# RWKV steps: unpadded values and right sides, 64-column products for each head, and diagonal blocks copied by ScalarE

### What is the reference?

```python
def wkv7_scan(r, w, k, v, kk, a, reverse):
    def step(state, inp):
        r_t, w_t, k_t, v_t, kk_t, a_t = inp
        sa = jnp.einsum('bhij,bhj->bhi', state, -kk_t)
        state = (state * w_t[..., None, :]
                 + sa[..., :, None] * (kk_t * a_t)[..., None, :]
                 + v_t[..., :, None] * k_t[..., None, :])
        y_t = jnp.einsum('bhij,bhj->bhi', state, r_t)
        return state, y_t
    S, B, H, N = r.shape
    state0 = jnp.zeros((B, H, N, N), jnp.float32)
    _, ys = lax.scan(step, state0, (r, w, k, v, kk, a), reverse=reverse)
    return ys
```

### What does the change do?

V and R0 hold 64 columns for each head, without zeros. The products for r and u write the two column halves of their block apart, y is computed in two halves of 64 partitions each, and the update ds uses one product for both heads' values in place of two. The additions to Y come ahead of those to the state, and the wait for TOK comes behind y. The diagonal 64x64 blocks, from which the inverse is begun, are copied out of PSUM by ScalarE, unmasked; the mask of pairs, now with its sign, is applied in place to both X and Z at once, by GpSimd for three groups and by VectorE for the last. The masking of the keys waits for the copies, and that of the last group comes after its inverse is begun.

```diff
+    c[:, a:a + HB] = -1.0 * ((r // 2 == q // 2) & (r > q))
+    c[:, a + HB:a + 2 * HB] = -1.0 * ((r // 2 == q // 2) & (r < q))
     a, n = RWM["ident_half"]
     c[:, a:a + HB] = r == q
...
-    V = [c(2 * CT * 2 * P).rearrange("p (d a e n) -> p d a e n", d=2, a=CT, e=2) for _ in range(2)]
+    V = [c(2 * CT * P).rearrange("p (d a n) -> p d a n", d=2, a=CT) for _ in range(2)]
...
-    R0 = e(2 * CT * 2 * P).rearrange("p (d a e n) -> p d a e n", d=2, a=CT, e=2)
+    R0 = e(2 * CT * P).rearrange("p (d a n) -> p d a n", d=2, a=CT)
...
-    def begin_inverse(eng, g, d, k, last, sem_):
-
-        src = (LL[g], BM[g])[(k + d) % 2]
-        dst = (X, Z)[k][g]
-        for o in HALF:
-            ins = eng.tensor_tensor(dst[o], src[o, :, o], b3(pair[o, HB * k:HB * (k + 1)]), ALU.mult)
-            if last and o is HALF[1]:
-                ins.then_inc(sem_, 1)
+    pairs_of_both = pair.rearrange("p (k n) -> p k n", k=2).unsqueeze(2).to_broadcast([P, 2, CT, HB])
+
+    def block_source(g, k, o):
+
+        d, par = g // 2, g % 2
+        at = 2048 * par + (1536 if (k + d) % 2 == 0 else 0)
+        step = P if (k + d) % 2 == 0 else 256
+        return F[o, at:at + CT * step].rearrange("p (a n) -> p a n", a=CT)[:, :, o]
...
-                    vt = vt_dram[bass.ds(chunks[d], 1), :, :].rearrange("o p (a e n) -> (o p) a e n", e=2, n=64)
-                    for par in range(2):
-                        sp.dma_start(V[c][:, d, :, par, 64 * par:64 * par + 64], vt[:, :, par, :]
-                                     ).then_inc(loaded[c], 16)
-
-            sp.wait_ge(cleared, 2)
+                    vt = vt_dram[bass.ds(chunks[d], 1), :, :].rearrange("o p n -> (o p) n")
+                    sp.dma_start(V[c][:, d].rearrange("p a n -> p (a n)"), vt).then_inc(loaded[c], 16)
...
                         pe.wait_ge(a_cp, s * 4 + (g - 1))
+                        pe.wait_ge(k_cp, s * 4 + (g - 1))
+                        pe.wait_ge(raw, s * 4 + (g - 1))
                     for p in range(CT):
...
                     last.then_inc(a_mm, 1)
-                pe.wait_ge(a_cp, s * 4 + 4)
+                pe.wait_ge(k_cp, s * 4 + 3)
+                pe.wait_ge(raw, s * 4 + 3)
                 for n, b in enumerate(JOINS):
                     for g, (d, par) in enumerate(groups):
-                        if n == 0 and g < 3:
-                            pe.wait_ge(init, s * 3 + (g + 1))
-                        elif n == 0:
-                            pe.wait_ge(init_last, s * 2 + 2)
+                        if n == 0:
+                            pe.wait_ge(a_cp, s * 4 + (g + 1))
+                            if g < 3:
+                                pe.wait_ge(init, s * 3 + (g + 1))
+                            else:
+                                pe.wait_ge(init_last, s + 1)
...
                         last.then_inc(p_mm, 1)
+                    if n == 0:
+                        pe.wait_ge(k_cp, s * 4 + 4)
                     for g, (d, par) in enumerate(groups):
...
                 for d, p in pairs:
 
                     r = F[:, 2048 + 512 * d + P * p:2048 + 512 * d + P * (p + 1)]
-                    nc.tensor.matmul(r, lhsT=inp[:, d, p, 0, :], rhs=sm[:, 3 * d + p, :], start=True, stop=False)
-                    for par in range(2):
-                        last = nc.tensor.matmul(r, lhsT=KM[2 * d + par][:, p, 0:P], rhs=v[:, d, p, par, :],
-                                                start=False, stop=par == 1)
+                    nc.tensor.matmul(r, lhsT=inp[:, d, p, 0, :], rhs=sm[:, 3 * d + p, :], start=True, stop=True)
+                    for q in HALF:
+                        last = nc.tensor.matmul(r[:, q], lhsT=KM[2 * d + (q is HALF[1])][:, p, 0:P], rhs=v[:, d, p, q],
+                                                start=False, stop=True, skip_group_check=True)
                     if p == CT - 1:
                         last.then_inc(r_mm, 1)
...
                     u = F[:, 3072 + 512 * d + P * p:3072 + 512 * d + P * (p + 1)]
-                    for par in range(2):
-                        last = nc.tensor.matmul(u, lhsT=INV[2 * d + par][:, p, :], rhs=R0[:, d, p, par, :],
-                                                start=par == 0, stop=par == 1)
+                    for q in HALF:
+                        last = nc.tensor.matmul(u[:, q], lhsT=INV[2 * d + (q is HALF[1])][:, p, :], rhs=R0[:, d, p, q],
+                                                start=True, stop=True)
                     if p == CT - 1:
                         last.then_inc(u_mm, 1)
                 def begin_y(d, p):
 
                     y = F[:, 2048 + 512 * d + P * p:2048 + 512 * d + P * (p + 1)]
-                    nc.tensor.matmul(y, lhsT=sm[:, 3 * d + p, :], rhs=inp[:, d, p, 1, :], start=True, stop=False)
-                    nc.tensor.matmul(y, lhsT=v[:, d, p, 0, :], rhs=KM[2 * d][:, p, P:2 * P], start=False, stop=False)
+                    for q in HALF:
+                        nc.tensor.matmul(y[q, :], lhsT=sm[:, 3 * d + p, q], rhs=inp[:, d, p, 1, :],
+                                         start=True, stop=True)
+                    for par, q in enumerate(HALF):
+                        nc.tensor.matmul(y[q, :], lhsT=v[:, d, p, q], rhs=KM[2 * d + par][:, p, P:2 * P],
+                                         start=False, stop=True, skip_group_check=True)
                     return y
 
 
                 begun = {d: begin_y(d, 0) for d in range(2)}
-                pe.wait_ge(t_cp, s + 1)
                 for d, p in pairs:
                     if p == 0:
                         pe.wait_ge(u_cp, s * 2 + (d + 1))
                     y = begin_y(d, p) if p else begun[d]
-                    for par in range(2):
-                        o, h = 64 * par, 64 * (2 * p + par)
-                        nc.tensor.matmul(y[o:o + 64, :], lhsT=U[:, d, h:h + 64],
-                                         rhs=BM[2 * d + par][:, p, P:2 * P], start=False, stop=False,
-                                         skip_group_check=True)
-                    last = nc.tensor.matmul(y, lhsT=v[:, d, p, 1, :], rhs=KM[2 * d + 1][:, p, P:2 * P],
-                                            start=False, stop=True)
+                    for par, q in enumerate(HALF):
+                        h = 64 * (2 * p + par)
+                        last = nc.tensor.matmul(y[q, :], lhsT=U[:, d, h:h + 64], rhs=BM[2 * d + par][:, p, P:2 * P],
+                                                start=False, stop=True, skip_group_check=True)
                 last.then_inc(y_mm, 1)
+                pe.wait_ge(t_cp, s + 1)
                 for d, p in pairs:
                     ds = F[:, 3072 + 512 * d + P * p:3072 + 512 * d + P * (p + 1)]
                     nc.tensor.matmul(ds, lhsT=TOK[:, 3 * d + p, :], rhs=U[:, d, P * p:P * (p + 1)],
                                      start=True, stop=False)
-                    for par in range(2):
-                        last = nc.tensor.matmul(ds, lhsT=TOK[:, 6 + 3 * d + p, :], rhs=v[:, d, p, par, :],
-                                                start=False, stop=par == 1)
+                    last = nc.tensor.matmul(ds, lhsT=TOK[:, 6 + 3 * d + p, :], rhs=v[:, d, p, :],
+                                            start=False, stop=True)
                 last.then_inc(s_mm, 1)
...
                 if first:
-                    act.wait_ge(zero, 5)
+                    act.wait_ge(zero, 4)
+                else:
+                    act.wait_ge(u_mm, s * 2)
+                for g in range(4):
+                    act.wait_ge(a_mm, s * 4 + (g + 1))
+                    k = groups[g][0]
+                    for o in HALF:
+                        last = nc.scalar.activation((X, Z)[k][g][o], block_source(g, k, o), ACT.Copy)
+                    last.then_inc(raw_l, 1)
+                    act.wait_ge(b_cp, s * 4 + (g + 1))
+                    for o in HALF:
+                        last = nc.scalar.activation((Z, X)[k][g][o], block_source(g, 1 - k, o), ACT.Copy)
+                    last.then_inc(raw, 1)
...
                     act.wait_ge(r_mm, s * 2 + (d + 1))
-                    src = F[:, 2048 + 512 * d:2048 + 512 * d + 384].rearrange("p (a e n) -> p a e n", a=CT, e=2)
-                    for par in range(2):
-                        last = nc.scalar.activation(R0[:, d, :, par, 64 * par:64 * par + 64], src[:, :, par, :],
-                                                    ACT.Copy, scale=-1.0)
-                    last.then_inc(r_cp, 1)
+                    nc.scalar.activation(R0[:, d].rearrange("p a n -> p (a n)"),
+                                         F[:, 2048 + 512 * d:2048 + 512 * d + 384], ACT.Copy, scale=-1.0
+                                         ).then_inc(r_cp, 1)
...
             def body(i, c, first):
                 s = i * 2 + c
-                for g, (d, par) in enumerate(groups[:3]):
-                    pool.wait_ge(a_cp, s * 4 + (g + 1))
-                    if not first:
```

(85 more changed lines are left out.)

### What did one profiled run look like?

The page is one execution under the profiler, slowest core; times in us unless marked ns, Lnnn a source line. Parts: engine busy times, 40 slices in busy tenths (PEclk is TensorE's granted clock), DMA queues, the critical chain, the costliest instruction groups (busy, mean ns, idle before and its releaser), DMA issues. The chain is left out here.

```text
span 4163.6 us, 50828 instructions
## 1 busy us (share of the span) xinstructions
PE 3721.6 (89%) x21926; PEld 2385.5 (57%) x21926; DVE 1954.7 (47%) x2597; ACT 800.6 (19%) x1086; POOL 145.5 (3%) x168
## 2 busy tenths in 40 slices
PE   7999999899999999989969936799997739999996
PEld 3444478445667776667844413688886724444442
DVE  4334444324677777764446967555554450000001
ACT  2000000212444434440020134101101200000001
POOL 0000000000000000000000001011110000000000
PEclk9999999999999999999989956799998859999998
DMA  3011120200000000002021012411001327878775
GB/s 133 31 51 51 41 81 0 101 36 31 31 31 31 31 31 31 16 21 101 1 116 41 21 31 86 144 40 40 21 21 72 125 97 274 329 287 324 308 307 217
DMA packets 83413, 393.63 MB, mean 95 GB/s; under 512 B 17936, under 2 KB 45840, under 8 KB 64656
## 3 DMA queue, kind: packets, MB, share of 16 engines
q1 hardware_dynamic: 78608, 373.91, 23.3%
q0 software_dynamic: 4608, 16.78, 1.5%
HBM read 344.00 MB, written 46.66 MB: 94 GB/s over the span
## 5 line engine op out<-in xcount | busy, mean ns | idle before, releaser
L1212 PE MATMUL ps<-sb_ht,sb_ring 128*128 128x512 f32 x1024 | 444.5, 592 | 3.4 <-PEq L154 3.1
L2854 PE MATMUL ps<-sb_zt,sb_scr 128*128 128x512 f32 x1024 | 442.3, 592 | 1.1 <-ACT sb_scr L2918 1.1
L516 PE MATMUL ps<-sb_scr 128*128 128x256 f32 (+1 forms) x1248 | 408.5, 483 | 0.0
L2854 PEld LDWEIGHTS ps<-sb_zt,sb_scr 128*128 128x128 f32 x1024 | 194.5, 190 | 245.8 <-issue 244.4
L1212 PEld LDWEIGHTS ps<-sb_ht,sb_ring 128*128 128x128 f32 x1024 | 193.3, 190 | 241.6 <-issue 241.6
L516 PEld LDWEIGHTS ps<-sb_scr 128*128 128x128 f32 x1248 | 237.1, 190 | 161.9 <-issue 143.5
L516 PE MATMUL ps<-sb_ht,sb_scr 128*128 128x512 f32 (+1 forms) x736 | 273.6, 518 | 0.0
L516 PE MATMUL ps<-sb_ht,sb_ring 128*128 128x512 f32 x544 | 250.7, 606 | 16.6 <-PEq L154 16.6
L1315 PEld LDWEIGHTS ps<-sb_ring,sb_ht 128*128 128x128 f32 x2048 | 231.2, 192 | 7.7 <-issue 7.7
L2854 PE MATMUL ps<-sb_ring,sb_scr 128*128 128x512 f32 x512 | 226.9, 596 | 8.3 <-DMA sb_ring<-in_expert_gate 5.7
L2944 DVE TENSOR_SCALAR sb_scr<-ps,sb_par 128x1024 f32<-128x1024 f32 x16 | 20.5, 1284 | 449.1 <-PE ps L2854 449.1
(11 more groups left out here) (437 smaller groups left out, 5650.4 us busy)
## 6 DMA issues: line engine op xcount, KB each, us to landing
sb_ring<-in_expert_gate SPq DMA_DIRECT2D x32, 2048.0 KB, 14.2
sb_zt<-in_expert_up SPq DMA_DIRECT2D x32, 2048.0 KB, 18.2
sb_zt<-in_expert_down SPq DMA_DIRECT2D x32, 2048.0 KB, 7.6
sb_ring<-in_hgrn_heads SPq DMA_DIRECT2D x16, 1536.0 KB, 6.8
sb_ring<-in_pool_in SPq DMA_DIRECT2D x8, 2048.0 KB, 8.1
sb_zt<-rwkv_operands SPq DMA_DIRECT2D x16, 768.0 KB, 4.8
sb_ring<-in_mix_in SPq DMA_DIRECT2D x5, 2048.0 KB, 8.7
sb_scr<-in_x SPq DMA_DIRECT2D x16, 512.0 KB, 7.7
```

What stands on the lines that cost most here:

```text
L516: last = nc.tensor.matmul(out, lhsT=lhs[:, k, :], rhs=rhs[:, k, :], start=k == 0 and not add, stop=k == kt - 1, skip_group_check=add)
L1212: last = nc.tensor.matmul(M.ps[:, unit, half * 512:(half + 1) * 512], lhsT=w[:, k, cols], rhs=M.ht[:, k, half * 512:(half + 1) * 512], sta ...
L2854: last = nc.tensor.matmul(M.ps[:, unit, j * 512:(j + 1) * 512], lhsT=lhs[:, k, :], rhs=ww[:, k, :], start=k == 0, stop=k == KD - 1)
```

### What were the times without the change?

| what | before |
|---|---|
| median of 3 runs | 4167.41 us (4165.17 to 4169.3) |
| the profiled execution | 4165.39 us, span 4163.6 us |
| busy TensorE, VectorE, ScalarE, GpSimd | 3721.6, 1954.7, 800.6, 145.5 us |
| ScalarE's waits for its last copy of a step (L2541), 7 of 8 steps | from 2761.1 to 3140.7 us, 63.3 us apart |
| 2830 to 2885 us, in the RWKV steps: TensorE, VectorE, ScalarE, GpSimd | 51.39, 33.77, 4.08, 10.00 us of 55; granted clock 0.94 |
| one VectorE operation on 128x384 float32 (L2588) | 0.56 us |

### Did it help?

Change in run time: -1.7%.

The changed kernel takes 4096.07 us (median of 4 runs, 4091.54 to 4098.44) against 4168.35 us before (4 runs beside it). The ratio is 0.9826, with a 95% interval of 0.9809 to 0.9843, so it is 72 us faster. The profiled executions take 4095.84 and 4165.39 us, with spans of 4094.1 and 4163.6 us.

What follows compares the result with a forecast made beforehand. The prediction took TensorE as the bound in the RWKV stage (busy 51.4 of 55 us), waiting only for VectorE. Savings of 3.5 + 1.3 + 1.2 + 1.0 = 7.0 us a step, 56 us in all, gave 4112 us, range 4084 to 4144.

Steps and rivals of the forecast that it cites:

- The outputs y: On TensorE: all twelve instructions of a y block in halves, 0.055 us apart, 0.66 us a block, saving 3.5 us a step.
- The state update: On TensorE: the update of the state loses 12 instructions of 0.11 us, saving 1.3 us a step.
- The right sides r and u: On TensorE: half the columns save 2.6 us a step if moving columns set the pace, nothing if loads do; 1.2 taken.
- The masks and the start of the inverse: On VectorE: last inverse starts with fewer block products, partly offset by waits for copies and the last key mask; 1.0 us a step.
- The forecast's way to a slower kernel: Halves don't overlap (y +0.6 us a step), copies lengthen the masks (+5.0), against gains 1.3 and 2.5: 4182 us; chance of slower 0.03.

### Why was the prediction right in its time, and which steps of its sum were off?

The forecast was 4112 us with a range of 4084 to 4144; 4096.07 us was measured. The main cause of the gain is on TensorE, behind the joins: from VectorE's first copy of u to its addition to the state, the stretch of the outputs y and the state update, a step fell from 12.70 to 8.23 us, which is 36 of the 72 us, and a kernel with the part behind the joins alone (values and right sides without zeros, y in halves, one product fewer a block in the state update) showed the same 4.5 us and took 4120.22 us against 4166.66 us.

**The outputs y.** The forecast was that a block's twelve instructions with 64 weight columns start 0.055 us apart, 0.66 us a block in place of 1.24, for 3.5 us a step. The trace after has 0.65 us a block, and y as a whole fell from 7.41 us (2891.65 to 2899.06) to 4.08 us (2858.28 to 2862.36), 3.3 us. By the rates of the trace the old block, 6 x 0.11 and 4 x 0.055 us, would be 0.88 us; the other 0.36 us went into the changes between full and half width, by this estimate. The reason given was that the two halves of the array run side by side. In a kernel that issued 28 instructions of one half in a run they start 0.11 us apart, the stretch took 10.90 us in place of 8.23, and the kernel 4124.94 us; so the turns between halves are what gives the pace, and not the smaller product by itself. The Trainium skill, "TensorE: Matmul & The Clock Gate", section "Part 3: Packing small matmuls — row/col tiling", says that small matmuls in different tiles of the array can run at the same time; the 0.055 us seen here agrees.

**The state update.** The forecast was 1.3 us a step for six products fewer; it fell from 4.11 to 2.88 us, 1.2 us.

**The right sides r and u.** This step was mis-sized. The forecast took 1.2 us a step as a middle between 0 and 2.6 us, for half the moving columns; the stretch that holds r and the first half of u fell from 9.35 to 9.25 us, and all products for u from 2.84 to 2.79 us. Half the moving columns brought nothing under full-width weights: 24 instructions stayed 0.11 us apart, and the weight loads at a mean of 192 ns. Cut by weights as well, into 48 instructions with 64 weight and 64 moving columns that take turns between the halves, they took 1.62 us (one run). Turns alone would not give that: each half did 24 instructions there, under 0.07 us apiece, and one with 64 weight and 128 moving columns took 0.11 us in its half. So the 128 weight columns set the pace of 0.11 us for u. The Trainium skill, "TensorE: Matmul & The Clock Gate", section "LDWEIGHTS (loading the stationary operand)", gives P / 1.2 ns for a load of P columns; an estimate by it is 107 ns for 128. The 0.11 us from one load to the next in the trace agrees, while the record of a single load is longer, 192 ns.

**The masks and the start of the inverse.** The forecast was 1.0 us a step. From VectorE's first mask to its first operation of the joins (it writes P1) it was 14.81 us before and 12.61 us after, 2.2 us. What the forecast named came about, at 0.6 us: the last inverse is begun in 1.1 us in place of 3.0 us, and each of four groups of masks takes 2.63 us on average in place of 2.29, 0.26 us of it waiting for ScalarE's copies. What it had no term for is VectorE's waiting for TensorE's triangles in that stretch, which fell from 2.62 to 1.01 us, by 1.6 us. A kernel with the copies and masks alone gained 1.36 us here (14.81 to 13.45); one with the part behind the joins alone gained 0.6 us, as the second group's triangles no longer wait for the addition to Y. That cause is read from the traces; no kernel changed this order by itself.

**The clock of TensorE.** The forecast had no term for it. Before, TensorE idled 2.38 us between a step's last triangular products and the first join of its inverses while VectorE masked, and 0.67 and 0.71 us more inside that join; its granted clock was then 0.50, 1.2 GHz, and the join took 5.98 us (mean of the last seven steps). In the changed kernel 4.55 us is the mean, and 4.02 us wherever the clock stayed at 1.00, 2.4 GHz. Over eight steps this is 9 us of the profiled gain. Filling the idle time of the kernel before with products that nobody reads took the half clock away from the last seven first joins, made each 4.02 us, and gave 15.4 us (4151.27 us against 4166.66 us), though it added work.

**The start of the stage.** This had no term either. From VectorE's first memset of the scan to its first mask are 19.29 us before (2630.23 to 2649.52) and 16.01 us after (2626.48 to 2642.49). The two memsets for V's zeros, 1.34 us each, are gone, and the first load of operands no longer waits for them: it is issued 0.2 us behind the first memset in place of 3.0 us. That is most of the 3.3 us. With the copies and masks alone the 19.3 us stayed, and with the part behind the joins alone they fell to 16.2 us.

Together, in the profiled executions: 35.8 us (y and the state update) + 16 us (masks) + 9.3 us (first joins) + 0.8 us (right sides) + 3.3 us (start of the stage) = 65 us. The scan's first memset itself came 3.8 us earlier; it lies between 2626.5 and 2632.1 us in the kernels traced here, whatever was changed in the scan, so that is no part of the change. The sum is 69 of 69.5 us.

That the total came within 16 us of the forecast is in part luck: two terms that were missing (1.2 us of clock a step and the start of the stage), a start of the scan that came 3.8 us earlier by chance, and a term for the masks that was half its size made up for the one for r and u that wasn't there. The forecast's way to a slower kernel, with halves that don't overlap and copies that lengthen the masks by 5 us a step, didn't come about: the copies lengthened them by 1.4 us.

Still open: in two of its last seven steps the changed kernel had half clock at the first join, with the same idle times ahead of it as in the other five, and three other kernels with the same masks and the same idle times (variants of y and u) had it in five to seven. With the copies and masks alone it began a little earlier against the step each time, from 1.4 us behind the first P1 in the second step to 0.9 us in the last, so it isn't tied to one instruction. The runs tie the half clock to the idle time, but not why it comes in one step and not in the next.

### What carries over to other kernels?

Price a small float32 product by the slower of two rates, that of its weight columns and that of its moving columns. In these kernels, at full clock, an instruction with 128 of either took 0.11 us, and one with 64 of both under 0.07 us in its half. So zeros taken out of the moving side alone (24 instructions, 2.84 to 2.79 us) bought next to nothing, and zeros taken out of the weight side halved the time from one instruction to the next, but only where neighbours in the queue lie in different halves of the array. Before tuning a join or a chain on TensorE, look at the granted clock behind each wait: filling the wait ahead of the first join brought 15.4 us with no work taken out. And a gain of one microsecond a step can be eaten by the clock, so compare stretches of a step beside the total.

### What did the runs show of the hardware that was not expected?

- Matmuls of different halves start out of the order of the code, as the trace records them. With six instructions of one half ahead of six of the other, one of the other half started at 2867.27 us, ahead of three instructions of the first half that the code has before it (2867.38 to 2867.59), and y lost only 0.27 us a step; with 28 in a run it lost 2.67 us. The kernel before has it too, where halves of 64 rows meet: the third group's first triangular product starts at 2909.53 us, the second group's last at 2909.96. The Trainium skill, "TensorE: Matmul & The Clock Gate", section "Part 3: Packing small matmuls — row/col tiling", says that matmuls keep strict program order in start and end; these records differ, and the measurement decides.
- Weight loads of different halves overlap: with the products for u cut into quarters, 48 loads of 64 columns took 1.48 us, 0.03 us apart, though the mean of one load of 64 columns is 137 ns and a load of 128 columns comes every 0.11 us.
- Extra work made the kernel faster: 12 products a step more on TensorE, 15.4 us less in all.
- A shorter stretch gave next to nothing in the total: cutting the products for u into quarters took 1.23 us from each step, and half clock at all of the last seven first joins, 0.9 us more for each, took most of it back (one run, 4094.11 us against 4096.07 us).
